# Three more outputs from raw float32 weights, and parts of x1, y and the sums further to the front of the queues

## The chip, the cores and the metric

The kernel runs on all 8 cores of one Trainium2 chip, one program, each core on its own 256 of 2048 positions. The cores do not talk to each other. The time is the device time of the slowest core, in microseconds (us).

## The reference

One layer of a hybrid decoder trunk with its short-convolution mixer and its gated convolutional FFN; c is one conditioning vector. Model width 1024, FFN width 2816, 3 taps in both convolutions.

```
cond = silu(c)
mod = cond @ ada_w + ada_b                      # 6 x 1024
sh1, sc1, gt1, sh2, sc2, gt2 = split(mod, 6)
h = rmsnorm(x, ln_mix_g) * (1 + sc1) + sh1
b, c, xh = split(h @ sc_in, 3)                  # 3 x 1024
y = (b * causal_dwconv(c * xh, sc_conv)) @ sc_out
x = x + gt1 * y                                 # x1
h = rmsnorm(x, ln_ffn_g) * (1 + sc2) + sh2
u, g = split(h @ ffn_up, 2)                     # 2 x 2816
out = x + gt2 * ((silu(causal_dwconv(u, ffn_conv)) * g) @ ffn_down)
```

The result stays close to float32 since each operand of most products is cut into a high half that the fp32r format holds and a low half (the rest), and three of the four partial products are taken.

## The kernel before

Everything is transposed: features on the 128 partitions, positions along the row, 256 own positions and up to 4 of a halo in front (N1 = 260, N2 = 258). The weights come as 98 units of 128 x 1024 (512 KB), 8 tiles of 128 x 128 each: units 0 to 23 for sc_in (U_IN), 24 to 31 for sc_out (U_OUT), 32 to 75 for ffn_up (U_UP), 76 to 97 for ffn_down. In the first 8 units a unit holds one chunk k of the input for 8 outputs; from unit 8 on a unit holds one output o with all 8 chunks k. Outputs o = 3k, 3k+1, 3k+2 of sc_in are the three gates of chunk k of y: copied by ACT (copy_c), multiplied with that by DVE (make_m, L668), and, after the convolution over m (ACT's tap_m, L483, DVE's taps L676, L679), multiplied in by DVE (make_y, L683).

A unit takes this way. SP loads it into one of 7 raw slots (load_weights, L358). ACT writes the high half (split, L418, w_hi), DVE the low half (split, L662, w_lo), both into rings of 6 slots. PE does 24 matmuls on it (product, L862, L865, L866: high x high, high x low, low x high). Units 6, 7 and 8 are RAW_UNITS: neither ACT nor DVE touches them, and PE multiplies the float32 weights by the float32 h in one matmul instruction per tile (raw_product, L874). For that h must be there in float32 (h_in): chunks 0 to 2 lie in h, 3 to 5 in sq, 6 and 7 in the last places of the rings for y and m in work. A raw slot of a split unit is free when DVE has made w_lo; that of a raw unit when PE has started the next unit (w_used). SP waits for that in load_weights, and everything behind it in SP's queue waits too.

DVE also makes the adaLN vectors: 48 blocks of 512 KB (ada, 8 slots, loaded by SP between the units, load_ada, L363), one multiply-and-sum instruction each (add_up, L597). Blocks 0 to 15 belong to the first scale and shift, 16 to 39 are spread over steps 10 to 33, the others come much later.

The order of ACT's and DVE's queues is written out by hand, by steps: step s stands for the moment at which PE has done unit s-1. mixer_step(o) = max(7, o) + 1 is the step that uses output o. In each step from 9 on ACT writes, in this order: copy_c, scales and shifts of the adaLN block of the step before, squares of x1 and v_hi (those d with mixer_out_step(d) == s), the high half of unit s+4, h_hi, tap_m, y_hi. DVE writes: y_lo of the step before, make_m, add_mixer (x1, L694), make_y, the low half of unit s+3, the mean, y_lo of the last chunk, h, the adaLN block of the step, v_lo. Each instruction waits on counting semaphores for its inputs, and an engine that waits holds all that stands behind.

y is cut into y_hi and y_lo too (L487, L687; both lie in mid_hi and mid_lo, and the profile calls them so). In the sc_out stage units 24, 25, 26 are first done with chunks 0 to 6 of y, then all three with chunk 7, then unit 27 and so on. DVE adds each output, times the gate, to x (add_mixer, x1). ACT squares x1 (L411) into sq, PE sums the squares over partitions with a column of ones (sum_chunk, L888, 3 matmuls a chunk), DVE takes the mean (take_mean, L622), POOL its power -1/2 (L394), PE spreads it to all partitions (spread_rstd, L901). Meanwhile units 32 to 37, the first six outputs of ffn_up, are already done on v = x1 * scale without rstd (v_product) and rescaled afterwards. From unit 38 on PE needs the normalized h (scale_h L645, h_hi L466, h_lo L655).

## Time and profile before

| | us |
|---|---|
| median of 3 runs | 328.41 (328.29 to 330.31) |
| the profiled execution | 329.78 |
| its span on the slowest core (core 6) | 328.2 |
| spans of the 8 cores | 322.9 to 328.2 |
| PE busy | 307.8 (94%) |
| DVE busy | 246.3 (75%) |
| ACT busy | 169.6 (52%) |
| POOL busy | 4.7 (1%) |
| DMA | 79.20 MB, mean 241 GB/s |

The span runs from the first to the last instruction of a core; the execution's own time also holds what lies around it. Shares of busy time are means over stages with different limits. A matmul's end is modelled in the trace: matmuls 0.12 us apart are shown as 0.28 us long. Times in the text are microseconds from the start of core 6's span.

### The profile page before, as it was taken

How to read it: one execution, taken by the hardware profiler on the slowest of the kernel's cores; microseconds unless marked ns; L12 is line 12 of the kernel's file. 1: busy time of each engine (PE TensorE's matmuls, PEld its weight loads, DVE VectorE, ACT ScalarE, POOL GpSimd, SP SyncE). 2: the span in 40 equal slices, each digit the busy share in tenths (PEclk: the TensorE clock that was granted, in tenths of full speed). 3: DMA queues.
4: the chain of work that ended last, by engine and by line, in shares of the span. 5: the costliest groups of instructions: out<-in, count | busy, mean ns of one | idle time of the engine just before them, and what ended most of it. 6: DMA issues, size and time to landing. Idle time of an engine off the chain costs nothing.

```text
span 328.2 us, 7076 instructions; the slowest of 8 cores (322.9 to 328.2 us)
## 1 busy us (share of the span) xinstructions
PE 307.8 (94%) x2464; PEld 300.9 (92%) x2464; DVE 246.3 (75%) x413; ACT 169.6 (52%) x299; POOL 4.7 (1%) x10
## 2 busy tenths in 40 slices
PE   6976789999998969999999999999999999999996
PEld 3965777999997969999999999999999999999996
DVE  0788985899999999959789999977787764535510
ACT  2446544844446476747486766546464653333300
POOL 1200000000000000020000000000000000000000
PEclk9999999999999969999999999999999999999999
DMA  6999999999999999953638878786685666744000
GB/s 183 309 309 342 339 335 322 320 313 334 347 338 331 309 331 337 312 181 129 204 117 287 263 254 231 252 257 236 196 270 188 197 193 203 226 157 133 31 18 16
DMA packets 22645, 79.20 MB, mean 241 GB/s; under 512 B 2513, under 2 KB 3665, under 8 KB 22610
## 3 DMA queue, kind: packets, MB, share of 16 engines
q1 hardware_dynamic: 22610, 78.75, 74.0%
q8 instruction: 20, 0.33, 0.4%
q14 instruction: 15, 0.12, 0.2%
HBM read 77.69 MB, written 1.05 MB: 240 GB/s over the span
## 4 chain that ended last, share of the span: by engine, by line
PE 66%; DVE 14%; DMA 6%; issue 6%; ACT 4%; SPq 2%; DVEq 0%; ACTq 0%
PE ps L862 21%; PE ps L866 21%; PE ps L865 21%; DMA raw<-weights 6%; DVE ada L597 5%; DVE w_lo L662 4%; PE ps L874 2%; SPq L363 1%; PE ps L888 1%; DVE h L645 1%; DVE h_lo L655 1%; ACT w_hi L418 1%; DVE work L679 1%; DVE work L683 1%; ACT sq L450 1%
## 5 line engine op out<-in xcount | busy, mean ns | idle before, releaser
L862 PE MATMUL ps<-h_hi,w_hi 128*128 128x258 f32 (+2 forms) x472 | 133.9, 284 | 9.9 <-DVE h_lo L633 8.7
L865 PE MATMUL ps<-h_lo,w_hi 128*128 128x258 f32 (+2 forms) x472 | 133.3, 282 | 0.0
L866 PE MATMUL ps<-h_hi,w_lo 128*128 128x258 f32 (+2 forms) x472 | 133.0, 282 | 0.0
L662 DVE TENSOR_TENSOR w_lo<-raw,w_hi 128x1024 fp32r<-128x1024 f32 x95 | 114.7, 1217 | 2.9 <-ACT w_hi L418 2.7
L418 ACT ACTIVATE w_hi<-raw 128x1024 fp32r<-128x1024 f32 x95 | 99.3, 1050 | 31.4 <-PE ps L862 27.1
L862 PEld LDWEIGHTS ps<-h_hi,w_hi 128*128 128x128 f32 x472 | 89.3, 189 | 11.8 <-issue 11.8
L865 PEld LDWEIGHTS ps<-h_lo,w_hi 128*128 128x128 f32 x472 | 88.9, 188 | 0.0
L866 PEld LDWEIGHTS ps<-h_hi,w_lo 128*128 128x128 f32 x472 | 88.8, 188 | 0.0
L862 PE MATMUL ps<-mid_hi,w_hi 128*128 128x256 f32 (+2 forms) x288 | 83.1, 288 | 1.8 <-DVE mid_lo L687 1.8
L866 PE MATMUL ps<-mid_hi,w_lo 128*128 128x256 f32 (+2 forms) x288 | 82.0, 285 | 0.0
L865 PE MATMUL ps<-mid_lo,w_hi 128*128 128x256 f32 (+2 forms) x288 | 82.0, 285 | 0.0
L597 DVE SCALAR_TENSOR_TENSOR ada<-ada,cond 128x1024 f32<-128x1024 f32 x48 | 57.9, 1217 | 0.5 <-DMA ada<-ada_t 0.5
L862 PEld LDWEIGHTS ps<-mid_hi,w_hi 128*128 128x128 f32 x288 | 55.2, 192 | 2.1 <-issue 2.1
L865 PEld LDWEIGHTS ps<-mid_lo,w_hi 128*128 128x128 f32 x288 | 56.0, 195 | 0.0
L866 PEld LDWEIGHTS ps<-mid_hi,w_lo 128*128 128x128 f32 x288 | 55.2, 192 | 0.0
L753 DVE SCALAR_TENSOR_TENSOR work<-ps,gate,x 128x256 f32<-128x256 f32 x8 | 3.9, 484 | 36.3 <-PE ps L866 36.3
L512 ACT ACTIVATE work<-ps,cols_sb 128x256 f32<-128x256 f32 x19 | 8.9, 468 | 26.7 <-PE ps L866 26.7
L727 DVE SCALAR_TENSOR_TENSOR work<-ps,cols_sb,work 128x256 f32<-128x256 f32 x19 | 9.1, 481 | 11.4 <-ACT work L512 11.4
L433 ACT ACTIVATE scale<-mod_sum,scale_bias,cols_sb 128x1 f32<-128x1 f32 x16 | 6.2, 387 | 21.5 <-DVE ada L597 21.5
L516 ACT ACTIVATE work<-work 128x256 f32<-128x256 f32 x22 | 9.2, 419 | 9.0 <-DVE work L730 8.8
L852 PEld LDWEIGHTS ps<-ones 128*128 128x128 f32 x62 | 9.7, 249 | 1.5 <-issue 1.5
L730 DVE SCALAR_TENSOR_TENSOR work<-ps,cols_sb,work 128x256 f32<-128x256 f32 x19 | 9.2, 484 | 2.0
(83 smaller groups left out, 191.3 us busy)
## 6 DMA issues: line engine op xcount, KB each, us to landing
raw<-weights SPq DMA_DIRECT2D x98, 512.0 KB, 6.1
ada<-ada_t SPq DMA_DIRECT2D x48, 512.0 KB, 15.0
x<-x_t SPq DMA_DIRECT2D x2, 520.0 KB, 5.3
out_t<-work SPq DMA_DIRECT2D x8, 128.0 KB, 3.0
cols_sb<-cols SPq DMA_DIRECT2D x1, 77.5 KB, 8.5
work<-c_row SPq DMA_DIRECT2D x1, 4.0 KB
```

The costliest lines, as they stand in the source:

```text
L418: act.activation(w_hi[:, n % SPLIT, :], raw[:, n % RAW, :], ACT.Copy).then_inc(w_hi_made, 1)
L512: act.activation(z(f), u[:, HALO:N2], ACT.Copy, scale=cols[:, tap:tap + 1]).then_inc(u_tapped, 1)
L516: act.activation(z(f), z(f), ACT.Silu).then_inc(silu_made, 1)
L597: dve.scalar_tensor_tensor(out=block_of, in0=block_of, scalar=1.0, in1=cond[:], op0=ALU.mult, op1=ALU.mult, accum_out=mod_sum[:, v * NK + ...
L662: dve.tensor_tensor(w_lo[:, n % SPLIT, :], raw[:, n % RAW, :], w_hi[:, n % SPLIT, :].bitcast(F32), ALU.subtract).then_inc(w_lo_made, 1)
L727: dve.scalar_tensor_tensor(out=z(f), in0=u[:, 1:1 + OWN], scalar=tap(1), in1=z(f), op0=ALU.mult, op1=ALU.add).then_inc(u_tap1, 1)
L730: dve.scalar_tensor_tensor(out=z(f), in0=u[:, 0:OWN], scalar=tap(0), in1=z(f), op0=ALU.mult, op1=ALU.add).then_inc(convolved, 1)
L852: pe.matmul(ps[:, SUMS - 1, 0:P], ones[:], ones[:], start=True, stop=True)
L862: first = pe.matmul(out_cols, hi, v_hi, start=start, stop=False)
L865: pe.matmul(out_cols, hi, v_lo, start=False, stop=False)
L866: op = pe.matmul(out_cols, lo, v_hi, start=False, stop=stop)
L874: return pe.matmul(ps[:, o % BANKS, 0:cut.stop - cut.start], raw[:, n % RAW, tile * P:(tile + 1) * P], h_in(k)[:, cut], start=k == 0, stop ...
```

## The change

- RAW_UNITS gains outputs 17, 20 and 22. They are no longer cut into halves by ACT and DVE; PE multiplies them raw, where they stand in the order of outputs. Their raw slots are freed by w_used. All 8 chunks of h must therefore stay in float32 until output 22: chunks 6 and 7 get a place of their own (more_h), and rows of work shrink from 264 to 260 elements.
- mixer_out_step(d) is one step earlier: add_mixer, the squares, v_hi and v_lo.
- y_hi(k) for k from 2 stands ahead of the squares and of ACT's split of its step; y_lo(k) for k from 2 stands behind DVE's split of the same step, no longer at the start of the next.
- take_mean(1) is one step earlier, the last two sums and spread_rstd(1) one or two outputs earlier on PE.

```diff
--- before.py
+++ after.py
@@ -73,7 +73,7 @@
 
 
 ADA_BLOCKS = [(v, k) for k in range(NK) for v in (1, 0)] + [(v, k) for v in (2, 4, 3, 5) for k in range(NK)]
-RAW_UNITS = (NK - 2, NK - 1, NK)
+RAW_UNITS = (NK - 2, NK - 1, NK, 17, 20, 22)
 SPLIT_UNITS = [n for n in range(UNITS) if n not in RAW_UNITS]
 
 
@@ -115,7 +115,7 @@
 
 
 def mixer_out_step(d):
-    return U_OUT + max(OPEN - 1, d) + 1
+    return U_OUT + max(OPEN - 1, d)
 
 
 def rescale_step(f):
@@ -138,12 +138,12 @@
 def split_until(s):
 
     if s < TILES:
-        return max(RAW_UNITS) + 1
+        return NK + 1
     return min(UNITS, s + 4 + (s > TILES))
 
 
 def splits_at(s):
-    return range(split_until(s - 1), split_until(s))
+    return [n for n in range(split_until(s - 1), split_until(s)) if n not in RAW_UNITS]
 
 
 LEAD = 3
@@ -206,7 +206,8 @@
         h = sb("h", [P, H_RING, N1])
         v_bias = sb("v_bias", [P, V_OUTS])
         v_halo_bias = sb("v_halo_bias", [P, V_PAIRS])
-        work = sb("work", [P, 4 * 3 * (N1 + 4)])
+        work = sb("work", [P, 4 * 3 * N1])
+        more_h = sb("more_h", [P, 2, N1])
         sq = sb("sq", [P, SQ_RING, N1])
         rstd = sb("rstd", [P, N1])
         mean_sq = sb("mean_sq", [P, 4])
@@ -223,7 +224,7 @@
         gate = sb("gate", [P, 2, NK])
         ps = ctx.enter_context(nc.psum_tensor("ps", [P, BANKS, 512], F32))
 
-        ROW = N1 + 4
+        ROW = N1
         PAIR = 2 * N1
         h_hi, h_lo = h_hi_rows[:, :, H_AT:H_ROW], h_lo_rows[:, :, H_AT:H_ROW]
         y_hi = mid_hi[:].rearrange("p f n -> p (f n)")[:, 0:NK * H_ROW].rearrange("p (k n) -> p k n", n=H_ROW)[:, :, H_ROW - N2:]
@@ -250,7 +251,7 @@
                 return h[:, k, :]
             if k < H_RING + SQ_RING:
                 return sq[:, k - H_RING, :]
-            return ring((NK - k) * Y_RING, Y_RING - 1, N1)
+            return more_h[:, k - H_RING - SQ_RING, :]
 
         def c_copy(k):
             return ring(0, k % Y_RING, N1)
@@ -567,6 +568,9 @@
                     if mixer_out_step(d) == s:
                         square(d)
                         make_v_hi(d)
+                for k in range(2, NK):
+                    if mixer_step(3 * k + 2) == s:
+                        make_y_hi(k)
                 if s > TILES:
                     for n in splits_at(s):
                         split(n)
@@ -583,7 +587,7 @@
                 for f in range(NF):
                     if up_step(2 * f) == s:
                         silu(f)
-                for k in range(NK):
+                for k in range(2):
                     if mixer_step(3 * k + 2) == s:
                         make_y_hi(k)
 
@@ -779,7 +783,7 @@
             make_first_h_lo(NK - 2)
             for s in range(TILES, LAST_STEP + 1):
 
-                for k in range(NK - 1):
+                for k in range(2):
                     if mixer_step(3 * k + 2) == s - 1:
                         make_y_lo(k)
 
@@ -811,10 +815,11 @@
                         make_v_shift_lo(i)
                 for n in splits_at(s)[1:] if s == TILES else splits_at(s - 1) if s > TILES + 1 else ():
                     split(n)
-                if s == U_UP + 1:
+                if s == U_UP:
                     take_mean(1)
-                if mixer_step(IN_OUTS - 1) == s:
-                    make_y_lo(NK - 1)
+                for k in range(2, NK):
+                    if mixer_step(3 * k + 2) == s:
+                        make_y_lo(k)
 
                 for k in norms_at(s):
                     scale_h(k)
@@ -949,19 +954,19 @@
                     op = product(k, o, ps[:, o, 0:cut.stop - cut.start], h_hi[:, k, cut], h_lo[:, k, cut], k == 0, False, False)
                     if o == TILES - 1:
                         op.then_inc(w_used, 1)
-            for o in range(TILES, max(RAW_UNITS) + 1):
-                pe.wait_ge(raw_loaded[o % RAW], 16 * (o // RAW + 1))
+            for o in range(TILES, IN_OUTS):
                 prev = o - BANKS
-                pe.wait_ge((c_copied, m_made, y_made)[prev % 3], prev // 3 + 1)
-                for k in range(NK):
-                    op = raw_product(o, o, k, k)
-                    if k == 0:
-                        op.then_inc(w_used, 1)
-                op.then_inc(chunk_done, 1)
-            pe.wait_ge(h_ready, NK)
-            for o in range(max(RAW_UNITS) + 1, IN_OUTS):
+                if o in RAW_UNITS:
+                    pe.wait_ge(raw_loaded[o % RAW], 16 * (o // RAW + 1))
+                    pe.wait_ge((c_copied, m_made, y_made)[prev % 3], prev // 3 + 1)
+                    for k in range(NK):
+                        op = raw_product(o, o, k, k)
+                        if k == 0:
+                            op.then_inc(w_used, 1)
+                    op.then_inc(chunk_done, 1)
+                    continue
+                pe.wait_ge(h_ready, NK)
                 take_unit(o)
-                prev = o - BANKS
                 pe.wait_ge((c_copied, m_made, y_made)[prev % 3], prev // 3 + 1)
                 for k in range(NK):
                     in_product(o, o, k, k)
@@ -1006,12 +1011,12 @@
                         pe.wait_ge(x1_made, NK - SUMS + o + 1)
                     for k in chunks:
                         v_product(n, o, k, o * V_CHUNKS + k % V_CHUNKS)
-                    if i == 0 and o == 1:
+                    if i == 0 and o == 0:
                         sum_chunk(NK - 2)
-                    if i == 2 and o == 1:
+                    if i == 0 and o == 2:
+                        sum_chunk(NK - 1)
+                    if i == 2 and o == 0:
                         spread_rstd(1)
-                if i == 0:
-                    sum_chunk(NK - 1)
             for o in range(V_GROUP, V_OUTS):
                 take_unit(U_UP + o)
                 for k in range(NK):
```

## Rows read from the trace of the kernel before

**Rows 1.** The cores: span, and mean granted TensorE clock.

```profile
core 6: 328.2 us, clock 0.990
```

**Rows 2.** The waits: engine, line, waited for; us in total, times, longest.

```profile
DVE mid_lo L706 <- ACT mid_hi L460: 1.1, 1, 1.1
DVE x L694 <- PE ps L866: 1.0, 3, 0.5
```

**Rows 3.** Stretches of core 6: us, busy us and instructions by engine, granted clock, DMA share, GB/s.

```profile
46.00:57.00 11.00, 10.65 (x48) 8.94 (x48) 6.13 (x13) 5.36 (x14) 0.00 (x0) 1.00 1.00 331
57.00:75.00 18.00, 17.73 (x146) 17.59 (x147) 16.10 (x27) 11.47 (x19) 0.00 (x0) 1.00 1.00 317
...
117.00:140.00 23.00, 22.37 (x177) 22.40 (x178) 22.01 (x39) 17.01 (x39) 0.35 (x1) 0.85 0.98 329
...
180.00:323.00 143.00, 143.00 (x1211) 143.00 (x1210) 95.97 (x142) 68.04 (x101) 0.00 (x0) 1.00 0.60 191
```

**Rows 4.** PE in order of time: start us, us, line, out<-in [idle before <-releaser].

```profile
92.50 0.36 PE L862 MATMUL ps<-h_hi,w_hi 128*128 128x260 f32 x1 [0.20 <-DVE w_lo L662]
...
102.99 0.36 PE L862 MATMUL ps<-mid_hi,w_hi 128*128 128x258 f32 x1 [1.61 <-DVE mid_lo L687]
...
110.96 0.36 PE L862 MATMUL ps<-mid_hi,w_hi 128*128 128x258 f32 x1 [0.18 <-DVE mid_lo L687]
...
117.63 1.89 PE L888 MATMUL ps<-ones,sq 128*86 128x1 f32 x12 [2.49 <-ACT sq L411]
...
157.09 0.36 PE L862 MATMUL ps<-h_hi,w_hi 128*128 128x258 f32 x1 [0.33 <-DVE h_lo L655]
```

**Rows 5.** PE's granted clock in stretches (behind the count), then PE in order of time.

```profile
38.00:46.00 8.00, 6.31 (x49) 1.00 0.97 336
...
117.60:124.00 6.40, 6.37 (x33) 0.50 0.97 322
...
124.93 0.37 PE L862 MATMUL ps<-mid_hi,w_hi 128*128 128x258 f32 x1
...
127.89 0.55 PE L888 MATMUL ps<-ones,sq 128*86 128x1 f32 x6
128.30 0.37 PE L862 MATMUL ps<-mid_hi,w_hi 128*128 128x258 f32 x1
```

**Rows 6.** DVE in order of time, ahead of the first adds to x.

```profile
114.15 1.22 DVE L662 TENSOR_TENSOR w_lo<-raw,w_hi 128x1024 fp32r<-128x1024 f32 x1
115.29 1.22 DVE L597 SCALAR_TENSOR_TENSOR ada<-ada,cond 128x1024 f32<-128x1024 f32 x1
...
116.44 1.27 DVE L694 SCALAR_TENSOR_TENSOR x<-ps,gate,x 128x258 f32<-128x258 f32 x3
```

**Rows 7.** PE in order of time, the raw products of units 6 and 7.

```profile
45.93 7.24 PE L874 MATMUL ps<-work,raw 128*128 128x260 f32 x32 [0.25 <-ACT work L450]
```

**Rows 8.** DVE in order of time: m(5) and m(7), six steps apart.

```profile
86.50 0.42 DVE L668 TENSOR_TENSOR work<-ps,work 128x260 f32<-128x260 f32 x1
...
105.04 0.42 DVE L668 TENSOR_TENSOR work<-ps,work 128x260 f32<-128x260 f32 x1
```

**Rows 9.** DMA issues at 49.75, 94.94, 115.86, one window each; last: us to landing.

```profile
raw<-weights SPq DMA_DIRECT2D x1, 512.0 KB, 8.6
...
raw<-weights SPq DMA_DIRECT2D x1, 512.0 KB, 14.7
...
ada<-ada_t SPq DMA_DIRECT2D x1, 512.0 KB, 17.6
```

**Rows 10.** ACT in order of time, around y_hi of k=2.

```profile
60.27 1.99 ACT L418 ACTIVATE w_hi<-raw 128x1024 fp32r<-128x1024 f32 x2
63.63 0.42 ACT L487 ACTIVATE mid_hi<-work 128x258 fp32r<-128x258 f32 x1 [1.36 <-DVE work L683]
```

**Rows 11.** POOL and DVE in order of time, between the mean and the first h.

```profile
139.65 1.70 POOL L394 TENSOR_TENSOR rstd_col<-mean_sq,minus_half 86x3 f32<-86x3 f32 x1 [124.47 <-DVE mean_sq L622]
...
144.22 0.48 DVE L645 SCALAR_TENSOR_TENSOR h<-x,scale,ps 128x258 f32<-128x258 f32 x1 [1.17 <-PE ps L901]
```

## The prediction

> **What bounds the kernel now.** I read the spans of the cores first, then the waits by engine, then the stretches, then PE in order of time, then the queues of DVE and ACT, then the DMA issues. Core 6 is the slowest with 328.2 us [rows 1]; the profiled execution took 329.78 us, so 1.6 us lie around the span, and it stands 1.4 us above the median of 328.41. Everything below is summed on core 6's span and taken off the median.
>
> By its waits DVE hardly stands still for anyone: the adds to x waited 1.0 us for PE in three pieces, the v shifts 1.1 us for ACT [rows 2]. The stretches show who is full where: DVE is busy 16.10 of 18 us from 57 and 22.01 of 23 us from 117 (between them it is fuller still), and DMA never falls below 0.98 there [rows 3]. From 180 to 323 PE is busy all 143.00 us with DVE at 95.97. So what counts is when PE gets through unit 38 and into that stretch; all behind it only shifts.
>
> PE's losses before that are few and have names [rows 4]: 0.36 us ahead of unit 21 (w_lo, at 92.50), 1.78 ahead of unit 24 (y_lo of k=6, 102.99), 0.34 at 110.96 (y_lo of k=7), 2.64 ahead of the first sum of squares (117.63), 0.50 in unit 38 (last h_lo, 157.09). The gap that the view names is some 0.15 us shorter than the loss, since the modelled end of a matmul runs past the next one's start. Behind the 2.64 us the granted clock is 0.50 from 117.6 to 124, that is 1.2 GHz [rows 5]. From 117.63 to 124.93 PE did two sums, unit 28 and a third sum, 7.30 us. The next unit with its sum took 3.37 us at full clock, 124.93 to 128.30, of which the sum is 0.41, so the same work is 3.37 + 0.82 = 4.19 us: 3.1 us lost to the clock.
>
> The 2.64 us come from DVE's queue: the first add to x (L694) starts at 116.44, directly behind adaLN block 32 at 115.29, while PE ended the outputs that it adds by about 112. PE needs ACT's square of that sum [rows 4, 6].
>
> **Raw units.** For each of 17, 20, 22 the change removes one w_hi on ACT and one w_lo on DVE and replaces 24 matmuls by 8 raw ones.
> - PE. The 24 raw products of units 6 to 8 leave two records each. The 32 records from 45.93 take 7.24 us, less 0.15 for the modelled end 7.09; they are 16 products, 0.44 us each [rows 7]. A split product is three matmuls 0.12 us apart (24 in the 2.96 us from 124.93 [rows 5]), 0.36 us. A unit of 8 is 3.53 against 2.88, so PE pays 0.65 us each, 2.0 in all. This is a loss on PE; whoever takes a record for a product would read a gain of 1.1 us a unit.
> - DVE. Back to back a split takes 1.14 us of the queue (114.15 to 115.29 [rows 6]); three are 3.4 us, and DVE is the full engine here. Six steps lie between 86.50 and 105.04, 3.09 us of DVE each [rows 8], against PE's 2.88 a unit. That is why PE's stalls grow from 0.36 to 1.78 us.
> - ACT loses 3 x 1.0 us of work; it has 1 us and more to spare ahead of each y_hi [rows 10], so nothing follows.
>
> **Slots and the SP queue.** Raw slot 17 was freed at DVE's split, now when PE starts the next unit. Load 24 was issued when split 17 ended at 78.9, load 27 at 88.1, load 29 at 94.9 [rows 9]. PE starts unit 18 at 83.5 now (92.14 less three units), plus 0.8 in the new kernel: 84.3. Unit 21 starts at 93.6, unit 23 at 100.1. So SP holds three times 5.2 to 5.5 us longer, with the adaLN loads behind it in the same queue. What hides it: the loads in flight. Load 29 landed 14.7 us after its issue; one issued at 49.75, with less ahead of it, landed after 8.6 us, and DMA was full both times [rows 3, 9]. The latency is thus mostly backlog, and a load that is held 5.4 us comes into a queue still 8 us deep and lands where it would have landed. Landings are then as before: raw 29 at 109.6, adaLN block 39, issued at 115.86 and the last one in this stretch, at 133.5. My DVE times want split 29 at 112.5 (114.15 less 2.8, plus 1.2 for the adds put ahead of it) and block 39 at 135.7; 1.2 us after landing is needed for ACT's half. The narrowest margin is 1.5 to 2 us. If that cover is gone the price is rival B.
>
> Rows and rule differ here. The Trainium skill, "DMA: Bandwidth & Descriptors", section "Queues, rings and completion order", says that each DMA engine takes descriptors in ring order, which speaks for the backlog reading; the same page's "Specifications" allow a core about 358 GB/s from HBM, by which a weight block and an adaLN block (1.05 MB) would land every 2.9 us as an estimate. The rows give 330 or less, 3.2 us a pair [rows 3], and the sum goes by those.
>
> **y halves.** y_hi(k), k from 2, now stands ahead of ACT's split s+4, and y_lo(k) behind DVE's split but ahead of the adaLN block. For k from 3 DVE does a split, y_lo and a block (2.6 us) before it needs that ACT split, which comes 0.33 + 1.05 us plus a semaphore after y: covered. For k=2 it is not. ACT made halves 12 and 13 from 60.27 while DVE worked on y(2); now it first waits for y(2) and makes y_hi at 63.63, so half 12 ends at 65.0 and DVE, which started split 12 at 64.49, starts it at 65.1 [rows 10]: +0.6 us on DVE, and 0.1 on PE. y_lo(6) now stands one block earlier: it released PE at 102.99 [rows 4]; less 3.4 for the splits and 1.1 for the place, plus the 0.6, it is done near 99.0. PE comes to unit 24 at 101.2 (102.99 less the 1.78) + 2.0 + 0.1 - 0.36 = 103.0, so the 1.78 us go, and 0.34 of y_lo(7) too. What is late next is PE itself: it ends unit 27 at 115.0 + 2.1 - 2.5 = 114.6, about as before. Up to here nothing is gained on PE; the gain sits in DVE's lead.
>
> **x1 one step ahead.** add_mixer 0 to 2 moves ahead of split 29 and block 32, 2.3 us, beside the 3.4 - 0.6 us. 116.44 becomes 111.3. PE ends outputs 24 to 26 between 111.1 and 112, so DVE may wait 0.1 to 0.8 us there; queued behind are split 29 (wanted by PE at 119) and v_lo, neither near. ACT squares by 113, PE asks at 114.6: the 2.64 us go, to 0.1. PE then has no pause over 0.3 us, so I take the clock to stay at 2.4 GHz, 3.1 us. PE's side of the gain is 0.3 + 2.5 + 3.1 = 5.9 us.
>
> **Sums, mean, spread.** The mean moves ahead of block 38, the sums up by 0.7 us, the spread by 0.7. PE would reach the spread at 143.31 - 5.9 - 0.7 = 136.7; the mean is ready near 133.3, POOL takes 1.70 us [rows 11]: no wait. The mean waits for the eighth sum, near 132, with DVE there at 133.2: about 1 us of room; behind it is block 38, so a miss costs its own length.
>
> **The end is set by DVE.** Now: block 39 starts at 139.43, DVE waits 1.1 us for ACT's shift [rows 2], does split 37, then waits 1.17 us for the spread and starts the first h at 144.22; the last h_lo ends at 156.94 and PE goes on at 157.09 [rows 4, 11]. Without the wait for the spread h would start at 143.05. New: 143.05 - 3.4 (splits) + 0.6 (k=2) - 0.9 to -1.0 (the adds' waits for PE [rows 2]) = 139.3. A DVE wait of 0.5 us in y(3), near 72, can take up most of the 0.6, giving 138.7. I take 138.9 to 139.1: 5.2 us before 144.22. The chain from first h to last h_lo stays 12.7 us, so PE goes on at about 151.8, with 5.3 us gained. PE by itself would be there at 150.7: it waits about a microsecond in small pieces in unit 38, and is not the limit. Forecast: 329.78 - 5.3 = 324.5 for this execution, 323.1 for the median. Bounds: 5.9 if DVE is quicker, 4.0 if it loses 0.8 us at the adds and 0.5 elsewhere; 322.5 to 324.4, and half a microsecond either way for the runs themselves.
>
> The alignment of the rows in work changes from 1056 to 1040 bytes. h and sq already have 1040, and their instructions show the same durations as rows in work. I cost it at zero; at 20 ns on each of some 60 DVE instructions it would be 1.2 us.
>
> **Rivals.**
> B, the data. If a load needs 15 us whatever is ahead of it, load 29 issued at 100.1 lands at 115.1, ACT's half ends at 116.2, and split 29 is 3.7 us later than I want it. Gain 1.6, 326.8 us. For it: DMA at 0.98 to 1.0 all along. Against: 8.6 us at 49.75.
> C, the clock falls again later. Unit 38 now holds small waits for h_lo, a microsecond together. If the clock falls behind them as it did at 117, it costs what it cost there, 3.1 us: gain 2.2, 326.2. Against it: from 38 to 46 PE stood twice for 1.38 us, and the granted clock stayed at 1.00 [rows 5].
> D, slower. The clock falls in the raw units because raw passes do not keep it up. Each fall costs 3.1 us, three make 9.3, less 5.3: 4.0 us slower, 332.4. It decides from the second fall on. Against it: the granted clock is 1.00 over 46 to 57 [rows 3], all but the last half microsecond nothing but raw products.
>
> **How the numbers follow.** Forecast 0.72, B 0.12, C 0.10, D 0.06. A measurement here can tell about 1%, 3.3 us. Faster by more is the forecast (0.72); within 1% are B and C (0.22); slower is D (0.06). The range 321.7 to 326.9 holds the forecast with the runs' spread and both B and C, leaving out D and a little on either side.
>
> **What would show it.** Right: no w_lo or y_lo wait on PE from 92 to 112; squares before PE asks for them and clock 1.00 from 117 to 125; raw products 0.44 us in units 17, 20, 22; DVE starts split 12 near 65.1; first h near 139, released by nothing on PE; last wait of PE near 151.7 on h_lo. Wrong: ACT waiting for raw<-weights ahead of splits 24 to 31; a granted clock of 0.5 anywhere after 60; the adds waiting over 1 us for PE; PE waiting at unit 24 still.

## The result, and the profile after

| | before | after |
|---|---|---|
| median | 329.61 us (21 runs, 326.94 to 334.31) | 327.33 us (21 runs, 324.12 to 339.35) |
| ratio to before | | 0.9917 (0.9892 to 0.9942) |
| profiled execution | 329.78 | 327.54 |
| slowest core, its span | core 6, 328.2 | core 0, 326.0 |
| first h, behind the first raw product, core 6 / core 0 | 98.29 / 97.0 | 94.8 / 94.72 |

The kernel became 0.8% faster, some 2.7 us by the ratio. The forecast was 5.3 us. Times that are compared between kernels count from the first raw product (unit 6), since cores differ by about a microsecond in when they get there (45.65 on core 0 after, 45.93 on core 6 before); the moment is called R below. Ratios leave out executions in which one die had a lower granted clock and was over 1% longer than the other, and those over 1.5% above the fastest of their kernel. The "middle core" is the median of the eight spans of an execution; its figures are medians over all executions in which every core had a mean granted clock above 0.95. A "late core" is one over 2.5 us beyond the middle core of its execution.

The cores of the kernel after: span and mean granted clock of each.

```profile
core 0: 326.0 us, clock 0.995
core 1: 322.6 us, clock 0.995
core 2: 322.1 us, clock 1.000
core 3: 320.6 us, clock 1.000
core 4: 322.4 us, clock 0.995
core 5: 321.2 us, clock 1.000
core 6: 320.7 us, clock 1.000
core 7: 322.2 us, clock 0.989
```

One core sets the time and is 3.4 us beyond the next; before it was core 6 [rows 1], 1.5 us beyond core 7. It is not the same core, and the reader should look at the others too: before, the six others had 322.9 to 323.9; now the seven others have 320.6 to 322.6.

PE of core 0 after, in order of time: start, duration, line, out<-in, [idle before <-releaser]. This answers to [rows 4, 7].

```profile
66.30 0.36 PE L867 MATMUL ps<-h_hi,w_hi 128*128 128x260 f32 x1 [0.20 <-DVE w_lo L666]
...
80.78 1.47 PE L879 MATMUL ps<-h,raw 128*128 128x258 f32 x6
82.08 1.47 PE L879 MATMUL ps<-sq,raw 128*128 128x258 f32 x6
83.38 1.03 PE L879 MATMUL ps<-more_h,raw 128*128 128x258 f32 x4
84.06 0.47 PE L867 MATMUL ps<-h_hi,w_hi 128*128 128x260 f32 x1
...
114.29 0.40 PE L893 MATMUL ps<-ones,sq 128*86 128x1 f32 x4
```

The 16 records of unit 17 are 8 products. From 80.78 to 84.41 less the 0.15 of the modelled end it is 3.5 us, 0.44 us a product, as worked out from [rows 7]. Behind 66.30 PE's next wait of more than 0.15 us is at 136.62, 0.27 us ahead of the spread: the stalls of 0.36, 1.78, 0.34 and 2.64 us of [rows 4] are gone.

DVE of core 0 after, in order of time. It answers to [rows 6, 10, 11].

```profile
64.82 2.36 DVE L666 TENSOR_TENSOR w_lo<-raw,w_hi 128x1024 fp32r<-128x1024 f32 x2 [0.52 <-ACT w_hi L419]
...
72.48 0.43 DVE L687 TENSOR_TENSOR work<-ps,work 128x258 f32<-128x258 f32 x1 [0.54 <-PE ps L871]
...
111.47 1.27 DVE L698 SCALAR_TENSOR_TENSOR x<-ps,gate,x 128x258 f32<-128x258 f32 x3
...
119.95 0.17 DVE L710 TENSOR_TENSOR mid_lo<-shift,mid_hi 128x4 fp32r<-128x4 f32 x1 [0.27 <-ACT mid_hi L461]
...
126.58 0.16 DVE L710 TENSOR_TENSOR mid_lo<-shift,mid_hi 128x4 fp32r<-128x4 f32 x1 [0.28 <-ACT mid_hi L461]
...
133.22 0.17 DVE L710 TENSOR_TENSOR mid_lo<-shift,mid_hi 128x4 fp32r<-128x4 f32 x1 [0.70 <-ACT mid_hi L461]
...
139.12 0.16 DVE L710 TENSOR_TENSOR mid_lo<-shift,mid_hi 128x4 fp32r<-128x4 f32 x1 [1.07 <-ACT mid_hi L461]
139.22 1.23 DVE L666 TENSOR_TENSOR w_lo<-raw,w_hi 128x1024 fp32r<-128x1024 f32 x1
140.37 0.48 DVE L649 SCALAR_TENSOR_TENSOR h<-x,scale,ps 128x258 f32<-128x258 f32 x1
```

The adds start at 111.47 instead of 116.44. The first h starts at 140.37 and waits for nobody: DVE's own queue sets it, as forecast, but it was wanted at 139. Four small waits for ACT's shifts stand in that queue, 2.32 us together. On core 6 before there was one of 1.1 [rows 2], but core 6 was not like most: on six of the eight cores there were three, 1.61 us together. DVE of core 0 before, in order of time:

```profile
128.14 0.16 DVE L706 TENSOR_TENSOR mid_lo<-shift,mid_hi 128x4 fp32r<-128x4 f32 x1 [0.27 <-ACT mid_hi L460]
...
134.75 0.17 DVE L706 TENSOR_TENSOR mid_lo<-shift,mid_hi 128x4 fp32r<-128x4 f32 x1 [0.27 <-ACT mid_hi L460]
...
141.04 0.17 DVE L706 TENSOR_TENSOR mid_lo<-shift,mid_hi 128x4 fp32r<-128x4 f32 x1 [1.07 <-ACT mid_hi L460]
```

Stretches of core 0 after: us, busy us and instructions of PE, weight load, DVE, ACT, POOL, then the granted clock, DMA share, GB/s. They answer to [rows 3, 5].

```profile
117.00:124.00 7.00, 7.00 (x64) 7.00 (x63) 6.73 (x12) 5.26 (x13) 0.00 (x0) 1.00 1.00 327
150.00:153.00 3.00, 1.30 (x8) 0.84 (x6) 2.69 (x9) 2.30 (x6) 0.00 (x0) 1.00 0.54 182
153.00:156.00 3.00, 2.76 (x13) 2.79 (x14) 2.09 (x7) 1.04 (x4) 0.00 (x0) 0.56 0.81 225
156.00:159.00 3.00, 3.00 (x25) 3.00 (x24) 2.31 (x4) 1.85 (x3) 0.00 (x0) 0.87 0.37 132
```

The granted clock no longer falls at 117. It falls at 153, to about 1.2 GHz, behind three waits of PE in unit 38:

```profile
151.33 0.36 PE L867 MATMUL ps<-h_hi,w_hi 128*128 128x258 f32 x1 [1.21 <-DVE h_lo L659]
...
152.31 0.36 PE L867 MATMUL ps<-h_hi,w_hi 128*128 128x258 f32 x1 [0.38 <-DVE h_lo L659]
...
153.24 0.46 PE L867 MATMUL ps<-h_hi,w_hi 128*128 128x258 f32 x1 [0.34 <-DVE h_lo L659]
153.49 0.42 PE L870 MATMUL ps<-h_lo,w_hi 128*128 128x258 f32 x1
```

Matmuls 0.12 us apart become 0.22 us apart from 153.24 on. The same three waits stand on core 3, where the clock stays at 1.00.

How the time of the two slowest cores divides, core 6 before and core 0 after: until R 45.93 and 45.65 (0.3 gained); R to unit 39 111.59 and 108.28 (3.3 gained); unit 39 to the end 170.68 and 172.07 (1.4 lost). Sum 2.2, and the spans say 328.2 and 326.0. Both cores needed some 3.8 us more behind unit 39 than most (the last section has this); core 0 lost another 1.4 there to the fall of the clock.

### The profile page after: what moved, and what is told of

It reads as the page before. It is cut to its first block, busy times and chain, and to the rows that moved or that the text cites. A ratio compares the mean times of both kernels' runs of the same rounds, so it can differ in the third digit from the quotient of the medians.

```text
span 326.0 us, 7024 instructions; the slowest of 8 cores (320.6 to 326.0 us)
## 1 busy us (share of the span) xinstructions
PE 307.5 (94%) x2440; PEld 299.1 (92%) x2440; DVE 242.9 (75%) x410; ACT 167.2 (51%) x296; POOL 4.7 (1%) x10
## 4 chain that ended last, share of the span: by engine, by line
PE 72%; DVE 11%; ACT 7%; issue 7%; DMA 2%; DVEq 0%; ACTq 0%; SPq 0%
PE ps L867 22%; PE ps L871 22%; PE ps L870 22%; PE ps L879 5%; DVE ada L601 5%; DVE w_lo L666 2%; ACT w_hi L419 2%; DMA x<-x_t 2%; DVE h L649 1%; DVE h_lo L659 1%; ACT h_hi L456 1%; ACT shift L444 1%; DVE work L617 1%; ACT sq L451 1%; ACT h L451 1%
## 5 line engine op out<-in xcount | busy, mean ns | idle before, releaser
L867 PE MATMUL ps<-h_hi,w_hi 128*128 128x258 f32 (+2 forms) x448 | 128.7, 287 | 10.7 <-DVE h_lo L637 8.0
L870 PE MATMUL ps<-h_lo,w_hi 128*128 128x258 f32 (+2 forms) x448 | 127.2, 284 | 0.0
L871 PE MATMUL ps<-h_hi,w_lo 128*128 128x258 f32 (+2 forms) x448 | 126.9, 283 | 0.0
L419 ACT ACTIVATE w_hi<-raw 128x1024 fp32r<-128x1024 f32 x92 | 96.3, 1051 | 33.1 <-PE ps L867 27.1
L666 DVE TENSOR_TENSOR w_lo<-raw,w_hi 128x1024 fp32r<-128x1024 f32 x92 | 111.1, 1219 | 2.6 <-ACT w_hi L419 2.2
L867 PEld LDWEIGHTS ps<-h_hi,w_hi 128*128 128x128 f32 x448 | 85.4, 191 | 13.1 <-issue 13.0
L870 PEld LDWEIGHTS ps<-h_lo,w_hi 128*128 128x128 f32 x448 | 85.2, 190 | 0.1
L871 PEld LDWEIGHTS ps<-h_hi,w_lo 128*128 128x128 f32 x448 | 85.1, 190 | 0.0
L867 PE MATMUL ps<-mid_hi,w_hi 128*128 128x256 f32 (+2 forms) x288 | 81.8, 284 | 0.0
L879 PE MATMUL ps<-more_h,raw 128*128 128x260 f32 (+1 forms) x48 | 11.4, 383 | 0.3 <-ACT more_h L451 0.3
```

Source lines behind the costliest of these rows:

```text
L419: act.activation(w_hi[:, n % SPLIT, :], raw[:, n % RAW, :], ACT.Copy).then_inc(w_hi_made, 1)
L666: dve.tensor_tensor(w_lo[:, n % SPLIT, :], raw[:, n % RAW, :], w_hi[:, n % SPLIT, :].bitcast(F32), ALU.subtract).then_inc(w_lo_made, 1)
L867: first = pe.matmul(out_cols, hi, v_hi, start=start, stop=False)
L870: pe.matmul(out_cols, hi, v_lo, start=False, stop=False)
L871: op = pe.matmul(out_cols, lo, v_hi, start=False, stop=stop)
L879: return pe.matmul(ps[:, o % BANKS, 0:cut.stop - cut.start], raw[:, n % RAW, tile * P:(tile + 1) * P], h_in(k)[:, cut], start=k == 0, stop ...
```

## The experiments

Four chips were used, each with its own runs of the kernel before; ratios are to those. First h and unit 39 count from R. Where a kernel leaves part of the change out, that is all it differs in.

A late core adds 3 us and more to an execution's time, and how many executions have one differs from kernel to kernel, partly by chance. So the ratios mix two things, and the middle core is the better gauge of an edit:

| kernel | chip | ratio | middle core, us | its before, us | executions with a late core | the same, before |
|---|---|---|---|---|---|---|
| after | | 0.9917 | 321.9 | | 11 of 19 | |
| 1 no raw units | 14 | 0.9966 | 324.4 | 324.2 | 3 of 8 | 8 of 10 |
| 2 raw units alone | 14 | 0.9871 | 322.4 | 324.2 | 1 of 5 | 8 of 10 |
| 3 y halves old | 14 | 0.9913 | 323.0 | 324.2 | 5 of 8 | 8 of 10 |
| 4 y(2) old | 7 | 0.9942 | 322.2 | 324.0 | 4 of 8 | 14 of 19 |
| 5 x1 old | 14 | 0.983 | 321.4 | 324.2 | 0 of 5 | 8 of 10 |
| 6 before, clock kept up | 7 | 0.9906 | 322.4 | 324.0 | 2 of 9 | 14 of 19 |
| 7 shifts late | 7 | 0.9778 | 318.8 | 324.0 | 8 of 10 | 14 of 19 |
| 8 clock kept up in 38 | 7 | 0.9832 | 320.8 | 324.0 | 0 of 3 | 14 of 19 |
| 9 before, held loads | 4 | 1.0005 | 323.7 | 324.0 | 5 of 9 | 7 of 21 |
| 10 three edits | 4 | 0.9965 | 319.1 | 324.0 | 11 of 11 | 7 of 21 |
| 11 three, x1 old | 4 | 0.9892 | 320.2 | 324.0 | 3 of 6 | 7 of 21 |

**1. No raw units.** Everything of the change but 17, 20, 22.

```
-RAW_UNITS = (NK - 2, NK - 1, NK, 17, 20, 22)
+RAW_UNITS = (NK - 2, NK - 1, NK)
```

> The changed kernel with outputs 17, 20 and 22 split again; all moves in the queues kept. I count from the first raw product (R) to the first normalized h (L649): 94.7 us in the changed kernel, 97.0 (core 0) to 98.3 (core 6) before. Theory (DVE's queue sets this stretch): the three splits come back on DVE, 3.4 us, first h 97.5 to 98.2 after R, the wait for y_lo ahead of unit 24 comes back with 1 to 2 us, and the time is 2.5 to 3.5 us above the changed kernel's, thus the same as before or up to 1 us slower. Rival (PE's 2.0 us for raw products is what ate the gain): first h at 93 to 94.7 and the time 0 to 2 us below the changed kernel's.

Ratio 0.9966 (0.9919 to 1.0013); first h 97.7 to 97.8, unit 39 at 111.0 to 111.5, against 94.4 to 96.3 and 107.8 to 109.6 after. PE waits again, in its rows 0.39 us for w_lo and 0.47 and 1.25 us for y_lo. The middle core is where it was before: the moves by themselves give nothing. The three raw units carry the gain, though each costs PE 0.65 us: DVE was the full engine.

**2. Raw units alone**, all moves left out.

```
 RAW_UNITS = (NK - 2, NK - 1, NK, 17, 20, 22)
-    return U_OUT + max(OPEN - 1, d)
+    return U_OUT + max(OPEN - 1, d) + 1
```

(y halves, sums, mean and spread back in their old places as well.)

> The kernel before with the three raw units alone (and the new place for the float32 h); no move in the queues. Theory (DVE's queue): adds to x start about 3.4 us earlier by themselves, near 67 after R, squares are there before PE ends unit 27 at 68.8, so neither the wait nor the fall of the clock comes, without any move. First h 93.0 to 94.7 after R, the time equal to the changed kernel's or up to 1.5 us below it. Rival (the x1 move carries the gain): PE waits for the squares again 1 us or more, the granted clock falls to 0.5 for 5 us, first h at 95.5 or later, time 1.5 to 3 us above the changed kernel's.

Ratio 0.9871 (0.9826 to 0.9916). First h came between 93.3 and 98.0 by core. The squares' wait was 0.35 to 2.49 us; on core 6, in order of time:

```profile
116.85 1.72 PE L889 MATMUL ps<-ones,sq 128*86 128x1 f32 x12 [2.49 <-ACT sq L412]
```

So on cores 0, 6 and 7 the wait stayed whole. On them ACT waited 12 to 16 us in all for raw weights (7 to 11 on the others) and DVE stood idle for ACT behind it. On cores 2, 3 and 5 the first h was as the theory had it, and core 5, with 93.29, had it 1.2 us earlier than any core after. Mixed: what 3.4 us of DVE are worth goes with whether the weights are there. The middle core is within 0.5 us of the whole change's.

**3. y halves in their old places.**

```
-                for k in range(2, NK):
-                    if mixer_step(3 * k + 2) == s:
-                        make_y_hi(k)
...
-                for k in range(2):
+                for k in range(NK):
                     if mixer_step(3 * k + 2) == s:
                         make_y_hi(k)
```

> The changed kernel with the y halves at their old places. Theory: DVE's 0.52 us wait for the high half of unit 12 goes, y_lo(6) comes 1.1 us later but still before PE asks for it at unit 24 (room of 3 us); first h 94.2 after R instead of 94.7, time 0 to 0.7 us below the changed kernel's. Rival (y halves were needed): PE waits for y_lo ahead of unit 24 or in its last chunk, over 0.3 us, and first h comes no earlier.

Ratio 0.9913 (0.9862 to 0.9964), first h 94.3 to 97.4: the gain of 0.5 us did not come on most cores. This is no clean test of it, since ACT waited 4.8 to 17.6 us for weights here and 0.8 to 5.6 after. ACT of core 6, in order of time:

```profile
79.41 1.06 ACT L419 ACTIVATE w_hi<-raw 128x1024 fp32r<-128x1024 f32 x1 [1.05 <-DMA raw<-weights]
80.53 0.42 ACT L488 ACTIVATE mid_hi<-work 128x258 fp32r<-128x258 f32 x1
...
85.90 1.06 ACT L419 ACTIVATE w_hi<-raw 128x1024 fp32r<-128x1024 f32 x1 [4.52 <-DMA raw<-weights]
```

Here y_hi stands behind a split, and that split may wait 1 to 4.5 us for its weights. For y_hi of the last chunk DVE waited 0.56 us on this core and 1.08 on core 0, and PE of this core then 0.64 for y_lo, so the rival came true on one core. With y_hi ahead of the split, as the change has it, y does not wait for the load. That use of the move was not in my prediction.

**4. Only y(2) back in its old place.** range(2, NK) becomes range(3, NK) and range(2) becomes range(3), for both halves.

> The changed kernel with the halves of y(2) alone at their old places. Theory: DVE's 0.52 us wait ahead of split 12 goes, PE's 0.37 us ahead of unit 12 too; on a core without late loads first h comes 0.5 us earlier (93.9 to 94.0 after R instead of 94.46), time 0.3 to 0.8 us lower. Rival (the loads bind, so DVE only waits elsewhere): ACT's waits for raw weights grow by as much and first h stays at 94.4 or later.

Ratio 0.9942 (0.9889 to 0.9994). On cores 2 and 6, where ACT waited least for weights (1.1 and 1.9 us), first h came at 94.0 and 93.84, against 94.45 at best after: the 0.5 us are there. On the others ACT waited 3.5 to 6.4 us for weights and h came at 94.6 to 95.8. No gain in the time.

**5. x1, sums, mean and spread in their old places.**

```
-    return U_OUT + max(OPEN - 1, d)
+    return U_OUT + max(OPEN - 1, d) + 1
...
-                if s == U_UP:
+                if s == U_UP + 1:
```

> The changed kernel with the adds, squares, v halves, the last sums, the mean and the spread at their old places (raw units and y halves kept). Theory: DVE does the same work in another order; the adds start near 67.5 after R (65.8 in the changed kernel), PE ends unit 27 at 68.8 and waits under 0.3 us; the waits of DVE for ACT's v shifts (1.25 us in three pieces in the changed kernel) shrink to 0.6 or less; first h 94.0 to 95.3, time within 0.7 us of the changed kernel's. Rival (the move carries the gain): wait for the squares over 1 us, clock at 0.5, first h 96 or later, time 2 to 3 us above the changed kernel's.

Ratio 0.983 (0.9792 to 0.9869), but none of its five executions has a late core, which flatters it; the middle core has 321.4 against 321.9 after. PE of core 3 in order of time, and under it stretches of the same core with the granted clock behind POOL's count:

```profile
116.57 1.30 PE L893 MATMUL ps<-ones,sq 128*86 128x1 f32 x12 [1.67 <-ACT sq L412]
```

```profile
116.00:122.00 6.00, 5.31 (x35) 5.28 (x36) 6.00 (x12) 5.21 (x14) 0.00 (x0) 0.72 0.99 335
122.00:126.00 4.00, 4.00 (x41) 4.00 (x39) 4.00 (x8) 2.77 (x6) 0.00 (x0) 1.00 1.00 350
```

The wait is back (0.24 to 1.73 us), and the fall of the clock on six of eight cores, and still it is not slower: first h 93.6 to 96.0, only 0.3 to 0.6 us of waits in unit 38, no fall of the clock there, and 166.8 to 167.1 us from unit 39 to the end on all cores. What moving x1 gains at 117 it gives back in DVE's waits for ACT and at unit 38.

**6. The clock kept up in the kernel before.** Twelve products of ones, which nothing reads, fill PE's wait ahead of the squares; they add work.

```
                     if d == OPEN:
+                        for _ in range(12):
+                            pe.matmul(ps[:, RSTD, 0:P], ones[:], ones[:], start=True, stop=True)
                         for i in range(OPEN - 2):
```

> The kernel before with 12 matmuls of ones on ones (0.22 us each, 2.6 us, into a bank that is free) in PE's wait ahead of the first sum of squares: the wait keeps its length, but PE is not idle in it. Nothing else is changed. Theory (on most cores DVE's queue, not PE, sets the first normalized h): the granted clock stays at 1.00 from 117 to 125, PE wins 2.2 to 3.5 us there, and first h moves only by the 0.66 us that DVE waits for the spread: from 97.0 to 96.3 after R on the typical core; time 0.3 to 1.0 us below the kernel before. Rival (the clock's loss was on the path, as my forecast had it on core 6): first h 95 or earlier and the time 2 to 3 us lower.

Core 6, in order of time and then a stretch:

```profile
115.23 2.84 PE L994 MATMUL ps<-ones 128*128 128x128 f32 x24
117.91 1.27 PE L888 MATMUL ps<-ones,sq 128*86 128x1 f32 x12
```

```profile
117.00:124.00 7.00, 6.88 (x65) 6.83 (x64) 7.00 (x13) 5.94 (x15) 0.00 (x0) 1.00 0.99 326
```

The same stretch of core 0 in the kernel before, where the clock did fall:

```profile
117.00:124.00 7.00, 6.17 (x44) 6.14 (x45) 7.00 (x14) 5.78 (x15) 0.00 (x0) 0.76 0.99 325
```

Ratio 0.9906 (0.986 to 0.9952), first h 96.3 to 96.4 on all cores. The granted clock stays at 1.00. What that gives depends on the kind of core. In the profiled execution of the kernel before, cores 1 and 6 have 0.53 in this stretch, a first h at 98.1 and 98.3, and gain 2.0; the six others have 0.76, so they lost about half as much to the clock (0.24 of 7 us is 1.7 us, an estimate), have a first h at 97.0 to 97.2, and gain 0.7. DVE's queue, which did not change, is reached after that much. Over all executions core 6's kind is the more common: of 400 cores in 50 executions of the kernel before, on three chips, 230 had a mean granted clock of 0.99 or less, as cores 1 and 6 have. So the middle core gains 1.7 us, from 324.0 to 322.4, most of what the whole change gives it.

**7. The shifts' low halves behind DVE's split.** On top of the change; in the kernel after they stand ahead of it.

```
+                for n in splits_at(s)[1:] if s == TILES else ...:
+                    split(n)
                 for i in range(V_UNITS):
                     if v_shift_step(i) == s - 1:
                         make_v_shift_lo(i)
-                for n in splits_at(s)[1:] if s == TILES else ...:
-                    split(n)
```

> The changed kernel with DVE's low halves of the v shifts behind the split of the same step instead of ahead of it. Theory: DVE's four waits for ACT there, 0.27, 0.27, 0.70 and 1.07 us, fall inside the split's 1.14 us and go: first h 2.0 to 2.3 us earlier, 92.2 to 92.5 after R on a core without late loads; PE's waits in unit 38 shrink from 2.4 us to under 1, its clock no longer falls behind them on any core; time 2.0 to 3.2 us below the changed kernel's. Rival (late loads or PE take over): first h earlier by under 1 us, or PE waits for the v shifts or the spread over 1 us.

DVE of core 0, in order of time:

```profile
133.15 0.15 DVE L710 TENSOR_TENSOR mid_lo<-shift,mid_hi 128x4 fp32r<-128x4 f32 x1
...
137.86 0.16 DVE L710 TENSOR_TENSOR mid_lo<-shift,mid_hi 128x4 fp32r<-128x4 f32 x1
138.04 0.48 DVE L649 SCALAR_TENSOR_TENSOR h<-x,scale,ps 128x258 f32<-128x258 f32 x1
```

No wait for ACT's shifts is left. First h at 92.01 (94.72 after), unit 39 at 105.35 (108.28), 0.39 us of wait left in unit 38, no fall of the clock. Seven of eight spans are 318.0 to 319.0; over all ten executions the middle core has 318.8, 3.1 us under that of the kernel after. The ratio 0.9778 (0.9721 to 0.9836) says too much: it rests on three executions. In the seven others the slowest core was 6 to 9 us beyond the middle one at a mean granted clock of 0.98 or more, and they are left out by the rule of 1.5%, while the kernel before keeps its late cores in. The median of all ten is 327.0, against 329.5 before on this chip. So the edit is worth 3 us to a typical core, and little of it reaches the time.

**8. The clock kept up in unit 38.** Ones products again, ten of them, in the three waits of the kernel after.

```
+                        if k >= 5:
+                            for _ in range((6, 2, 2)[k - 5]):
+                                pe.matmul(ps[:, RSTD, 0:P], ones[:], ones[:], start=True, stop=True)
                         pe.wait_ge(h_ready, NK + k + 1)
```

> The changed kernel with ten matmuls of ones on ones (0.22 us each) in PE's three waits for h_lo in unit 38, 6, 2 and 2 of them. Theory (the clock falls behind those waits on some cores, 0, 1, 4 and 7 in the changed kernel's profile, costing 1.0 to 1.5 us each): the granted clock stays at 1.00 after 150 on all cores; unit 39 starts where it did, within 0.3 us; from there to the end every core but one with slow matmuls needs 166.8 to 167.1 us, where those four needed 167.9 to 168.5; time 0.3 to 1.2 us lower. Rival (the longer ends have another cause): ends of 168 us remain on three or more cores.

First stretches of core 0:

```profile
150.00:153.00 3.00, 3.00 (x26) 2.86 (x25) 2.69 (x9) 2.30 (x6) 0.00 (x0) 1.00 0.58 172
153.00:156.00 3.00, 3.00 (x27) 2.96 (x27) 2.17 (x7) 1.10 (x3) 0.00 (x0) 1.00 0.53 195
```

From unit 39 to the end all eight cores take 166.8 to 167.0 us, where after cores 1, 4 and 7 took 167.8 to 168.4 and core 0 took 172.07. So the fall of the clock at unit 38 costs 1.0 to 1.5 us on the cores that have it. Ratio 0.9832 (0.9737 to 0.9926), from three executions without a late core; the middle core has 320.8 against 321.9 after.

**9. Only the held loads.** The kernel before, in which SP's loads 24, 27 and 29 wait as they do after.

```
+            if n - RAW in RAW_UNITS + (17, 20, 22):
```

> The kernel before with nothing but the hold: SP loads weight units 24, 27 and 29 only when PE has started units 18, 21 and 23 instead of when DVE has split 17, 20 and 22. No raw unit, no move. Theory (my forecast's step: the loads in flight cover the hold): loads 24, 27, 29 go out 3 to 5 us later and land less than 2 us later than before, ACT's waits for raw weights after 36 us from R grow to 2 to 5 us on some cores, and DVE's queue shifts by under 0.5 us at the first adds (70.5 after R before) on at least half of the cores. Rival (a load needs 15 us whatever is ahead): the first adds come 2 us or more later on all cores, and the time is over 1.5 us above the kernel before.

Ratio 1.0005 (0.9966 to 1.0045); the adds at 70.5 and first h at 97.0 to 97.1 (98.1 on core 1), as before. ACT's waits for weights grew, from at most 1.5 us on a core to at most 5.1, and moved nothing. In the kernel before, the hold costs nothing; on top of the raw units, where DVE is ahead, it was not tried by itself.

**10 and 11. Three edits together, with and without the move of x1.** The edit of 7, that of 4, and ACT's copy of rstd ahead of its first h_hi:

```
                 for k in norms_at(s):
-                    make_h_hi(k)
                     if k == 0:
                         copy_rstd(1)
+                    make_h_hi(k)
```

> The changed kernel with three edits of order: DVE's low halves of the v shifts behind the split, the halves of y(2) at their old places, and ACT's copy of the spread rstd ahead of the first high half of h. Theory: DVE's first h near 91.5 after R (92.0 with the first edit alone), its wait for the rstd copy (1.17 us) shrinks to about 0.5, the last h_lo comes 1.0 to 1.3 us earlier than with the first edit alone; unit 39 at 104.3 to 105.3 after R (105.35), limited by PE itself; time 0 to 1.0 us below the first edit alone, 4 us or more below the changed kernel's. Rival (PE or late loads bind by then): unit 39 no earlier than 105.35.

> The same three edits without the move of x1, the sums, the mean and the spread. Theory: the adds come near 67.5 to 69 after R, PE waits 0.5 to 1.8 us for the squares and the clock may fall behind that; first h then waits for the spread; unit 39 at 106 to 108.5 after R, 1 to 3 us later than with the moves kept: now that DVE's waits for ACT are gone, the move of x1 is worth its name. Rival (the move gives nothing in any setting): unit 39 within 0.5 us of the kernel with the moves.

With the move, four cores had first h at 91.6 to 92.7 and spans of 317.6 to 318.3. But the ratio is 0.9965 (0.9924 to 1.0006): cores 4, 5 and 7 ended at 324.8 to 327.6. Two things make them late. One is the longer time behind unit 39 (170.7 to 170.8 us, 3.8 more than on the others), which cores of other kernels have too. The other lies ahead of it. POOL on core 5 and on core 0, in order of time:

```profile
134.21 5.13 POOL L395 TENSOR_TENSOR rstd_col<-mean_sq,minus_half 86x3 f32<-86x3 f32 x1 [118.21 <-DVE mean_sq L626]
```

```profile
133.36 1.70 POOL L395 TENSOR_TENSOR rstd_col<-mean_sq,minus_half 86x3 f32<-86x3 f32 x1 [117.51 <-DVE mean_sq L626]
```

and PE of core 4, which then waits for it:

```profile
138.07 0.87 PE L906 MATMUL ps<-ident,rstd_col 86*128 86x86 f32 x6 [2.07 <-POOL rstd_col L395]
```

Behind that wait the granted clock was 0.69 to 0.85 from 140 to 150, and unit 39 started at 108.3 to 109.8, against 104.5 to 106.2 on the others. Each of the eleven executions had a late core, 3.9 to 9.0 us beyond the middle one in the ten that the ratio counts; whether POOL was slow in them all is not known, since one was profiled. Without the move: ratio 0.9892 (0.985 to 0.9933), middle core 320.2 against 319.1, squares' wait 0.43 to 1.72, and first h 92.6 to 97.0 with up to 2.44 us of wait for the spread. So once DVE no longer waits for ACT's shifts, x1's move is worth 1.2 us on the middle core; by the slowest core, which is the metric, the kernel without the move is the faster one (a median of 324.0 against 326.7).

**12. The edit of 7 on the kernel before.**

> The kernel before, with one edit: DVE's v_shift_lo stands behind the split of the step instead of ahead of it. Theory: the 1.1 us that DVE waits there for ACT's shift of the last group go, but the first h then waits that much longer for the spread, which PE sets; first h stays at 97.0 us behind the first raw product on a typical core, the squares' wait at 2.48, ratio 1.000 +- 0.003. Rival (the place of the shift is worth as much by itself as it was on top of the change, 2.4 us): first h near 94.6, ratio 0.993 or less.

In each of its executions some cores had a mean granted clock of about 0.9, so there is no ratio. Cores 0 and 1 of the profiled one did not. DVE of core 0, in order of time:

```profile
144.18 0.48 DVE L645 SCALAR_TENSOR_TENSOR h<-x,scale,ps 128x258 f32<-128x258 f32 x1 [2.44 <-PE ps L901]
```

Without that edit the wait was 0.66 on core 0 and 1.17 on core 6 [rows 11]. DVE is earlier and only waits longer for the spread; first h stands at 98.46 on core 0 and 97.06 on core 1, the two levels that the kernel before has by how far the clock falls behind the squares' wait. The edit that was worth 2.4 us on top of the change (94.45 to 92.01 on the best cores) is worth nothing where PE sets the spread, as far as two cores show.

## Why the prediction was wrong

The forecast was 5.3 us, the outcome about 2.7. The step that failed is the sum under "The end is set by DVE": it kept DVE's waits for ACT's shifts at the 1.1 us of core 6 before, and they grew to 2.3. Point by point:

- **Raw units.** Right: 0.44 us a product (3.5 us a unit), DVE relieved, and experiment 1 shows the gain hangs on them. The granted clock did not fall in them; rival D is out.
- **Slots and the SP queue.** Right about the landings, incomplete about the slack. Load 24 is issued at 84.61 instead of 79.01 and lands at 94.11 instead of 93.31; 27 lands at 103.05 for 103.23, 29 at 110.04 for 109.64 (core 0 after, core 6 before). So held loads land within 0.8 us of their old time, with 9.2 to 9.8 us from issue to landing in place of up to 14.7 [rows 9]; that is the backlog, and experiment 9 shows that in the kernel before the hold costs nothing. The Trainium skill, "DMA: Bandwidth & Descriptors", section "Queues, rings and completion order", says that each DMA engine takes its descriptors in ring order; these landings, which come in the order of issue, agree with it. But landings as before meet an engine that is now ahead, and ACT waits for weights: 0.8 to 5.6 us by core. ACT of core 2 after:

```profile
85.09 1.06 ACT L419 ACTIVATE w_hi<-raw 128x1024 fp32r<-128x1024 f32 x1 [2.47 <-DMA raw<-weights]
```

  On that core first h came at 96.33, 1.9 us later than on core 3, which waited 0.8 us. That wait is for unit 21, loaded at 69.72, ahead of any held load; two more on this core, 1.23 and 1.65 us, are for the held loads 24 and 27, which land 0.6 and 0.9 us later than on core 2 before. This is rival B's effect, for the most part without B's mechanism. My margin of "1.5 to 2 us" was taken from core 6 near 110 and not checked near 85, where the raw units first bite.
- **y halves.** The wait at split 12 was forecast at 0.6 and is 0.52. I let "a wait of 0.5 us in y(3)" take up most of it; that wait is still there (0.54 at 72.48). Both y_lo stalls of PE went. What else the move does, to let y pass a split that waits for its load (experiment 3), I had not seen.
- **x1 one step ahead.** The adds at 111.47 against 111.3, no wait at the squares, clock 1.00 from 117 to 124: right. What I left out is what the move takes away from ahead of the shifts. DVE makes an adaLN block, ACT makes the shift and its high half from it, and DVE then waits for that high half. ACT of core 0:

```profile
118.98 0.39 ACT L442 ACTIVATE halo_shift<-mod_sum,halo_bias,cols_sb 128x1 f32<-128x1 f32 x1 [0.45 <-DVE ada L601]
...
119.65 0.21 ACT L461 ACTIVATE mid_hi<-shift 128x4 fp32r<-128x4 f32 x1
```

  So ACT is idle there and not behind. With nothing between block and shift DVE waits 1.07 us (139.12, as before the change); each v_lo or add that stands between, 0.40 us, takes that much off. The move leaves two of them instead of four ahead of the first shift (0.27 at 119.95, where DVE had not waited) and takes the add from ahead of the third (0.70 at 133.22, where 0.27 stood). On core 6's ledger three waits of 0.27, 0.28 and 0.70 us are new, since there the adds' own waits for PE had hidden them; on the six cores of the other kind 0.70 us is new.
- **The end is set by DVE.** Its sum failed. 139.0 was 93.1 from R; the best cores measure 94.45 and core 0 94.72. The missing 1.4 to 1.6 us are the waits for ACT's shifts, put at 1.1 as they stood and grown to 2.32 (1.25 more), and y(3)'s wait, which was to take up 0.3 and did not. Experiment 7 takes the shifts' waits out, and first h comes at 92.01. Late weights then add 0.3 us on core 0, 0.5 on the middle core and up to 1.9, a term that the sum did not have. The base was core 6's alone, 98.29; in the same execution six cores stood at 97.0 to 97.2, so that for them no more than 3.9 of the 5.2 us was to be had, even by the forecast. Core 6 itself gained 3.5 (94.81 after), core 0 2.3.
- **Rival C**, the clock behind unit 38's waits, at 0.10: it happened, on cores 0, 1, 4 and 7. The waits were put at a microsecond together and came to 2.4 (1.38, 0.54 and 0.50 with the modelled ends), and the fall that I had at 3.1 us costs 1.0 to 1.5 (experiment 8). They are that long only with x1's move (experiments 1 and 5). The argument against it, two waits of 1.38 us without a fall [rows 5], did not carry over. What decides between the cores stays open, since core 3 has the same waits and no fall.
- **PE's side of the gain**, 5.9 us, with the 3.1 of the clock in it, was not where the end was decided, as the prediction said. The clock's 3.1 us were worth 2.0 on core 6 and 0.7 on the six cores that had lost about half as much (experiment 6).
- **The rows of work.** Costed at zero, rightly: DVE's instructions on them take the same time before and after (427 ns for make_y, 486 for the taps, means on core 3).
- **The bound of the metric.** Not considered: in seven of the thirteen profiled executions with the full clock, those of before and after among them, one to three cores need 3.8 us more from unit 39 to the end at a granted clock of 1.00 (below), and 11 of 19 executions after had a late core. Such a core sets the time whatever the kernel does before, and so blurs any gain of this size.

What the main figures sum to on a core of the more even kind (core 3): 3.4 of splits and 0.66 of the spread's wait gained, 4.1; less 0.5 at split 12 and 0.7 of more waits for ACT's shifts, 2.8. Measured are 2.5 (97.0 to 94.46); the rest of 0.3 lies in pieces that I did not separate. From there to the end the fall of the clock at unit 38 takes 1.0 to 1.5 on half of the cores.

## What to carry to other kernels

Take the base of a forecast from several cores, and the clock's loss only as far as the next full engine lets it through: filling a wait shows that in one run. Where one late core sets the time, compare the middle core too, and count the executions that have a late one. When work moves to the front of an engine's queue, list the waits that it had covered where it stood; here small instructions at the wrong side of DVE's split kept back 2.4 us. An edit that is worth that on one version can be worth nothing on another whose bound lies elsewhere (7 and 12).

## What the runs showed of the hardware that was not expected

A core can be slower with a granted clock of 1.00. Stretches 180 to 300 of cores 0 and then 7, both of the kernel before; the first count is PE's records:

```profile
180.00:300.00 120.00, 120.00 (x1038) 120.00 (x1037) 89.45 (x135) 64.73 (x97) 0.00 (x0) 1.00 0.75 222
```

```profile
180.00:300.00 120.00, 120.00 (x1015) 120.00 (x1014) 87.38 (x132) 63.37 (x96) 0.00 (x0) 1.00 0.68 220
```

PE is full on both, and core 7 does 2.2% less. Matmuls of 256 columns, the last stage, stand 0.118 us apart on the mean instead of 0.113; to the end that makes 170.7 for 166.9 us. The traces show it on cores 6 and 7 before, 0 after, and 0, 2, 1, 2 and 4, 5, 7 in experiments 1, 3, 7, 9 and 10. Late cores come in all but two kernels; experiment 10, with 11 of 11 executions against 7 of 21 before on the same chip, suggests that the kernel has a part in it. The cause was not tried.

POOL's power took 1.70 us on most cores and 5.13 on three (experiment 10), where PE then waited 2.07 us and more for it; it took 3.98 on core 1 in experiment 7 and 2.85 on core 7 in experiment 11. The first four of these cores are also slow behind unit 39, the last is not, and other cores that are slow there have 1.70. The cause was not tried either.

The clock fell behind waits of 1.38, 0.54 and 0.50 us (with the modelled end) in unit 38 on four of eight cores, and on the four others with about the same waits it did not; in experiment 1, with the same waits, it fell on six.
